# Batch 1's normed tiles beside the second attention stage: turned by transposing transfers of SyncE instead of TensorE and a copy on ScalarE

## The chip, the cores and the metric

The kernel runs on the 8 cores of one Trainium2 chip. Each core computes 2 of the 16 batches with the same program, and no core talks to another. The metric is the device time of the slowest core, in microseconds (us), as the median of several executions. A page of the profile and a trace come from one further execution, and show its slowest core, core 4.

## The reference

A trunk of two layers over `x` (16 x 2048 x 1024, float32). The change lies in the even layer's first step: the RMSNorm, and the projections that read its result.

```python
def rms_norm(x, g):
    return x * rsqrt(mean(x * x, -1) + EPS) * g

for i in range(2):
    h = rms_norm(x, pre_norm_g[i])
    if i % 2 == 0:      # even: block-sparse attention (4 heads of 128) beside a causal pooling mixer
        z = h @ w_in    # q, k, v, gate of attention, pooling input, gate of pooling
        q, k = rope_partial(q), rope_partial(k)
        att  = moba_attention(q, k, v) * silu(ga)      # 8 blocks of 256 keys, own block and top 3
        pool = multiscale_pool(pu, pool_w, pool_scale) * silu(gb)
        y = concat([att, pool]) @ w_out
    else:               # odd: diagonal state-space layer beside a convolution module
        y = odd_mixer(h, ...)
    x = x + rms_norm(y, post_norm_g[i])
```

## The kernel before, in words

A core holds one batch's normed input turned around, `hT` (128 channels x 8 channel blocks x 2048 positions, bf16), since TensorE contracts over partitions. A batch's 2048 positions come in 16 tiles of 128. For tile `tt` of batch `b`: SyncE loads `x` into one of three buffers `xb` (item `xl`); in item `nrm` ScalarE squares it and sums (its elementwise output is a scrap written to `hb[tt % 2]`), VectorE adds the epsilon, GpSimd takes the power, and VectorE writes the normed tile as bf16 into `hb[tt % 2]`; in item `tr` TensorE turns the tile with eight 128x128 transposes against an identity into a PSUM bank, and ScalarE copies it into `hT` (L1261). There are two `hb` buffers, so `nrm` of tile `tt + 2` waits until tile `tt` has been turned.

The even layer runs in units `u` = 0 to 3: unit `u` is batch `u // 2` and one pair of heads. The projections of a unit (`qk`, `V`, `ga`, `pu`, `gb`, each eight or sixteen matmuls, in four chunks `c` of 512 positions), the turning of the rotary part (`rot`), the pooling (`win`, `pm`) and the statistics (`st`, `bias`, `gate`, `selT`) are computed beside the attention of the unit before it. Attention of a unit is 40 steps; step `n` is `S` (scores on TensorE into `pS`, then the exponential on ScalarE, L1422) and `PV` (the product with V into `pXY` and the row sums into `pZ`, after that exponential). After steps 3, 11, 23 and 39 a group of query rows ends: ScalarE copies `pXY` to `XYs`, VectorE copies `pZ` to `Zs` and takes reciprocals (`rz`), and GpSimd multiplies and hands the result to SyncE for a store to `mix` (item `ao`). The next `PV` waits for both copies.

Batch 1's 16 tiles are normed and turned beside the attention of unit 1, the second attention stage, because unit 2 is the first to project batch 1. The order of all work is one list, `SCHED`, made by `schedule()`: every engine, SyncE's queue among them, walks through this list and executes its own part of each item in order. `attention_items` spreads the side items over the 40 steps by their costs in `COST` (a projection 8, `tr` 3, `gap` 6), so that each step gets an equal share. Items in `NEEDS_BANK` take the next of three PSUM banks in turn. `made(it)` waits until TensorE has finished an item, `taken(it)` until its bank was read.

SyncE's queue holds the loads of `x`, the rope tables (`cs`), four transfers of 32 partitions for each rotated or copied part of q and k (L803, from `prep` to `buf`), and the stores of `pm` and `ao`. A load `xl(i)` waits on `n_hb`, that is until `nrm(i - 3)` has written its `hb`.

Of the kernel before, what the change touches and what calls it, by code (L numbers as in the profile page):

```python
# [85 lines left out]
def proj_items(u, normed):  # L86
    b = u // 2
    lead = []
    if normed:
        lead = [("nrm", b, 0), ("nrm", b, 1)] if b == 0 else []  # L90
        for tt in range(4):
            lead.append(("tr", b, tt))
            if b or tt < 2:
                lead.append(("nrm", b, tt + 2))
            if b and tt < 3:
                lead.append(("gap", b, tt))
    chunks = []
    for c in range(3):
# [9 lines left out]
        if normed:  # L108
# [6 lines left out]
            for i in (3, 2, 1, 0):  # L115
                tt = 4 * c + 4 + i
                ins = [("tr", b, tt)]
# [256 lines left out]
def build():  # L374
# [36 lines left out]
    with ExitStack() as top:  # L411
# [3 lines left out]
        def sem(name):  # L415
# [122 lines left out]
        q_sq, q_stm, q_dv, q_pl, q_bias, k_sum, k_bar, g_sel = [  # L538
            sem(k) for k in ("q_sq", "q_stm", "q_dv", "q_pl", "q_bias", "k_sum", "k_bar", "g_sel")]
# [8 lines left out]
        cb_u, cb_s = sem("cb_u"), sem("cb_s")  # L548
        cb_st = [sem("cb_st0"), sem("cb_st1")]
# [9 lines left out]
        v_mm, v_p, v_a, v_w, v_cw, y_mm, y_out, c_mm, c_cp, c_sq, c_st, l_c = [  # L559
            sem(k) for k in ("v_mm", "v_p", "v_a", "v_w", "v_cw", "y_mm", "y_out", "c_mm", "c_cp", "c_sq", "c_st", "l_c")]  # L560
# [14 lines left out]
        def room(e, it):  # L575
            if TURN[it]:
                e.wait_ge(r_free[BANK[it]], TURN[it])

# [187 lines left out]
        with nc.Block() as block:  # L766
            @block.sync
            def _(e):
                e.dma_start(out=gv[:], in_=pre_g[0:1, :].partition_broadcast(128)).then_inc(n_g, 16)
                for it in SCHED:  # L770
# [20 lines left out]
                    elif k in ("qk", "rot"):  # L791
# [165 lines left out]
            def _(e):  # L957
                e.wait_ge(s_id, 32)
                for it in SCHED:
# [11 lines left out]
                    elif k in ("qk", "ga", "pu", "gb"):  # L971
# [44 lines left out]
                    elif k == "bias":  # L1016
                        u = it[1]
                        e.wait_ge(q_stm, u + 1)
# [3 lines left out]
                    elif k == "gate":  # L1022
                        u = it[1]
                        e.wait_ge(k_bar, u + 1)
# [200 lines left out]
            def _(e):  # L1225
                for it in SCHED:
# [24 lines left out]
                    elif k == "nrm":  # L1251
# [3 lines left out]
                        if i >= 2:  # L1255
                            made(e, ("tr", (i - 2) // 16, (i - 2) % 16))
# [36 lines left out]
                    elif k == "yb":  # L1293
                        b, m, c = it[1:]
                        made(e, it)
                        if (b, m, c) == (0, 0, 0):
                            e.wait_ge(l_c, 1)
# [11 lines left out]
                    elif k == "n1":  # L1309
# [5 lines left out]
                        else:  # L1315
                            made(e, ("tr", 1, 14 + i))
# [116 lines left out]
                    elif k == "out":  # L1433
# [6 lines left out]
                        else:  # L1440
                            made(e, ("tr", 1, 14 + hf))
# [3 lines left out]
            def _(e):  # L1445
# [4 lines left out]
                for it in SCHED:  # L1450
                    k = it[0]
                    if k == "nrm":
# [5 lines left out]
                        if i >= 2:  # L1458
                            made(e, ("tr", (i - 2) // 16, (i - 2) % 16))
# [81 lines left out]
                    elif k == "st":  # L1541
                        u, c = it[1:]
                        made(e, it)
                        if u and c == 0:
                            e.wait_ge(q_stm, u)
                            e.wait_ge(k_bar, u)
# [3 lines left out]
                    elif k == "statm":  # L1550
                        u = it[1]
                        taken(e, ("st", u, 3))
                        if u:
                            made(e, ("bias", u - 1))
                        e.tensor_tensor(out=statm[:].rearrange("p (a c) -> p a c", a=4), in0=stat[:].unsqueeze(1).broadcast_to([128, 4, 4]),
                                        in1=mask4[:].unsqueeze(2).broadcast_to([128, 4, 4]), op=ALU.mult).then_inc(q_stm, 1)
# [11 lines left out]
                    elif k == "kbar":  # L1568
# [4 lines left out]
                        e.tensor_scalar(out=kbar[:], in0=kb32[:], scalar1=1.0 / 256, scalar2=None, op0=ALU.mult).then_inc(k_bar, 1)  # L1573
# [405 lines left out]
```

## Time and profile before

| | |
|---|---|
| median of 3 runs | 1650.8 us (1650.37 to 1661.73) |
| the profiled execution: time | 1658.13 us |
| its span on core 4, the slowest | 1656.6 us (other cores 1631.5 to 1654.2) |
| TensorE busy on core 4 | 1395.9 us (84%) |
| VectorE, ScalarE, GpSimd busy | 907.1, 713.3, 428.6 us |
| the second attention stage in that trace | about 345 to 482 us |

The span runs from the first to the last instruction of a core; 1.5 us of the profiled execution's time lie around it. Busy shares are means over stages with different limits: what matters here is the stretch of the second attention stage.

### The profile page before, as it was taken

What the parts mean: (1) busy time and instruction counts of PE and PEld (TensorE: products, weight loads), DVE (VectorE), ACT (ScalarE), POOL (GpSimd) and SP (SyncE); (2) the same over time, 40 slices, a digit from 0 to 9 for tenths busy, and PEclk for the clock granted to TensorE, in tenths of its full rate; (3) what the DMA queues carried; (4) which work ended last, traced back from release to release, by engine and by line L of the source; (5) the groups of instructions that cost most, each with busy time, mean ns of one, the idle gap of its engine ahead of it and who ended that gap; (6) DMA issues with size and microseconds to landing.
All of it is one profiled execution on the core that took longest, in us unless ns stands there. A gap on an engine that the chain in (4) does not pass through costs nothing.

```text
span 1656.6 us, 26864 instructions; the slowest of 8 cores (1631.5 to 1656.6 us)
## 1 busy us (share of the span) xinstructions
PE 1395.9 (84%) x7672; PEld 654.4 (40%) x7672; DVE 907.1 (55%) x1451; ACT 713.3 (43%) x1174; POOL 428.6 (26%) x506
## 2 busy tenths in 40 slices
PE   3678899969999999868798998756999878788696
PEld 1334444334434443333344334323555334444242
DVE  2464443255435432467456666663666667676843
ACT  2555344546654445446332333551323623223522
POOL 2222242433122424222244322220000400113223
PEclk9677899979999999889799999987999989899998
DMA  9366633583243212566464534869886776899368
GB/s 197 111 130 156 140 76 65 99 163 100 89 122 75 64 33 55 132 197 213 139 142 115 140 122 132 249 204 205 234 239 177 217 223 175 213 228 207 110 106 123
DMA packets 175710, 244.96 MB, mean 148 GB/s; under 512 B 22952, under 2 KB 124072, under 8 KB 174928
## 3 DMA queue, kind: packets, MB, share of 16 engines
q1 hardware_dynamic: 119520, 151.13, 29.6%
q0 software_dynamic: 19696, 45.96, 18.8%
q10 hardware_dynamic: 36352, 46.15, 10.0%
q8 instruction: 67, 1.10, 0.3%
q14 instruction: 75, 0.61, 0.1%
HBM read 181.36 MB, written 87.85 MB: 163 GB/s over the span
## 4 chain that ended last, share of the span: by engine, by line
PE 54%; DVE 13%; issue 11%; DMA 10%; ACT 5%; POOL 3%; ACTq 2%; DVEq 1%; SPq 0%; POOLq 0%
PE pR L982 14%; PE pR L1127 11%; DMA buf<-cs 4%; PE pXY L1084 4%; PE pR L1107 4%; PE pS L1056 4%; PE pR L994 3%; DMA out<-prep 2%; DVE buf L697 2%; PE pZ L1087 1%; PE pZ L1127 1%; PE pS L1061 1%; PE pXY L1187 1%; DVE Zs L1609 1%; DMA XYs<-c_iota 1%
## 5 line engine op out<-in xcount | busy, mean ns | idle before, releaser
L982 PE MATMUL pR<-hT,Wr 128*128 128x512 bf16 x1280 | 325.1, 405 | 24.1 <-ACT prep L1273 6.3
L1127 PE MATMUL pR<-hT,buf 128*128 128x512 bf16 x1120 | 267.4, 391 | 20.0 <-DVE t L1683 12.0
L1422 ACT ACTIVATE PTt<-pS,biasb 128x1024 bf16<-128x1024 f32 (+3 forms) x160 | 157.7, 986 | 154.2 <-PE pS L1061 94.8
L982 PEld LDWEIGHTS pR<-hT,Wr 128*128 128x128 bf16 x1280 | 124.8, 103 | 182.4 <-issue 94.7
L1127 PEld LDWEIGHTS pR<-hT,buf 128*128 128x128 bf16 x1120 | 109.8, 100 | 148.0 <-issue 40.1
L1279 ACT ACTIVATE tb<-pR 128x512 f32<-128x512 f32 x120 | 71.3, 596 | 139.2 <-PE pR L982 68.9
L1812 POOL TENSOR_TENSOR ul<-ul 128x526 f32<-128x526 f32 (+3 forms) x80 | 88.8, 1110 | 145.8 <-ACT ul L1404 115.9
L1848 POOL TENSOR_TENSOR ost<-ost,half 128x1 f32<-128x1 f32 x64 | 38.6, 602 | 314.6 <-DVE ost L1634 279.4
L1107 PE MATMUL pR<-Wr 128*128 128x512 bf16 x352 | 89.5, 406 | 21.4 <-DVE prep L1630 18.9
L1084 PE MATMUL pXY<-PTt,buf 128*64 128x512 bf16 (+3 forms) x640 | 92.3, 367 | 10.9 <-ACT PTt L1422 10.9
L1442 ACT ACTIVATE prep<-pR 128x512 bf16<-128x512 f32 x82 | 48.8, 596 | 121.5 <-PE pR L1107 114.1
L1056 PE MATMUL pS<-buf 128*128 128x512 bf16 (+3 forms) x320 | 88.6, 359 | 0.0
L1696 DVE TENSOR_TENSOR pvs<-pS,buf 128x512 f32<-128x512 f32 x64 | 43.9, 686 | 64.0 <-PE pS L1168 63.3
L1107 PE MATMUL pR<-Wr,hT 128*128 128x512 bf16 x304 | 74.6, 395 | 5.2 <-DVE hT L1751 5.2
L1836 POOL TENSOR_TENSOR XYs<-XYs,Zs 128x512 f32<-128x512 f32 x32 | 42.3, 1342 | 123.1 <-DVE Zs L1609 123.1
L994 PE MATMUL pR<-Wr,hT 128*128 128x256 bf16 x512 | 65.3, 285 | 8.0 <-DVE buf L1499 7.8
L1460 DVE SCALAR_TENSOR_TENSOR hb<-xb,nst,gv 128x1024 bf16<-128x1024 f32 x32 | 45.2, 1412 | 39.9 <-POOL nst L1797 39.1
L1512 DVE SCALAR_TENSOR_TENSOR t<-tb,pR 128x512 bf16<-128x512 f32 x32 | 22.0, 686 | 78.3 <-ACT tb L1279 78.3
L1658 DVE SCALAR_TENSOR_TENSOR hb<-prep,nst,ul 128x1024 bf16<-128x1024 f32 x32 | 41.1, 1285 | 38.8 <-POOL nst L1861 38.8
L1107 PEld LDWEIGHTS pR<-Wr 128*128 128x128 bf16 x352 | 34.7, 103 | 65.3 <-issue 35.1
L1903 POOL TENSOR_TENSOR lnt<-buf,lmean 128x1024 f32<-128x1024 bf16 x6 | 14.2, 2365 | 176.1 <-DVE lmean L1718 167.4
L994 PEld LDWEIGHTS pR<-Wr,hT 128*128 128x128 bf16 x512 | 51.2, 102 | 21.6 <-issue 12.4
(278 smaller groups left out, 2487.1 us busy)
## 6 DMA issues: line engine op xcount, KB each, us to landing
xb<-x SPq DMA_DIRECT2D x64, 512.0 KB, 5.6
buf<-mat ACTq DMA_DIRECT2D x64, 320.0 KB, 4.8
out<-prep SPq DMA_DIRECT2D x32, 512.0 KB, 3.7
buf<-cs ACTq DMA_DIRECT2D x128, 128.0 KB, 5.5
Wr<-e_w POOLq DMA_DIRECT2D x40, 256.0 KB, 9.0
prep<-c_rope SPq DMA_DIRECT2D x16, 512.0 KB, 4.8
buf<-prep SPq DMA_DIRECT2D x256, 32.0 KB, 2.3
Wr<-mix SPq DMA_DIRECT2D x8, 1024.0 KB, 7.9
```

The costliest lines, as they stand in the source:

```text
L982: ins = e.matmul(rb(it), lhsT=w[:, q, :], rhs=hT[:, q, c * 512:(c + 1) * 512], start=(q == 0), stop=(q == 7))
L994: ins = e.matmul(rb(it)[:, hf * 256:(hf + 1) * 256], lhsT=hT[:, q, t * 128:(t + 1) * 128], rhs=w[:, q, :], start=(q == 0), stop=(q == 7))
L1056: ins = e.matmul(pS[:, h * 512 + off:(h + 1) * 512], lhsT=qkU[u % 2][:, 2 + h, kt * 128:(kt + 1) * 128], rhs=qkU[u % 2][:, h, q0:q1], star ...
L1084: e.matmul(pXY[64 * h:64 * h + 64, x * 512 + off:(x + 1) * 512], lhsT=Vu[u % 2][:, kt, h * 128 + x * 64:h * 128 + x * 64 + 64], rhs=p[:, h ...
L1107: ins = e.matmul(rb(it), lhsT=src[:, q, lo:lo + 128], rhs=wo[hf][:, q, :], start=(q == 0), stop=(q == 7))
L1127: ins = e.matmul(rb(it), lhsT=w1[n % 8][:, q, :], rhs=hT[:, q, c * 512:(c + 1) * 512], start=(q == 0), stop=(q == 7))
L1279: e.activation(out=tb[m % 2][:], in_=rb(it), func=AF.Tanh, scale=0.5).then_inc(t_done, 1)
L1422: e.activation(out=PT[g % 2][:, :, off:512], in_=pS[:, :].rearrange("p (h t) -> p h t", h=2)[:, :, off:512], func=AF.Exp, scale=scale, bia ...
L1442: e.activation(out=prep[:, 4096 + 512 * hf:4608 + 512 * hf], in_=rb(it), func=AF.Square, scale=1.0 / 32, accum_out=ost[:, col:col + 1]).th ...
L1460: e.scalar_tensor_tensor(out=hb[tt % 2][:], in0=xb[i % 3][:], scalar=nst[:, 3 * i + 2:3 * i + 3], in1=gv[:], op0=ALU.mult, op1=ALU.mult).t ...
L1696: e.tensor_tensor(out=p, in0=vbank, in1=cst1[n % 5], op=ALU.mult).then_inc(v_p, 1)
L1812: ins = e.tensor_tensor(out=lev[lv % 2][:, lo:528], in0=src[:, lo:528], in1=src[:, lo - sh:528 - sh], op=ALU.add)
```

## The change

The turning of batch 1's 16 tiles becomes item `trd`. TensorE and ScalarE have no part in it. SyncE issues one transposing transfer for each tile, from `hb[tt % 2]` straight into the tile's 128 columns of `hT`, and it counts on one of two new semaphores `n_ht`, by the tile's parity. `turned(tt)` waits until the transfer has landed. The squares of `nrm` on ScalarE and the normed write on VectorE (from tile 2 of batch 1 on) and the first projection of each chunk of unit 2 on TensorE now wait for that. For tile 0 SyncE also waits until TensorE has done `selT` of unit 1, after which nothing reads the old `hT`. `trd` is in neither `COST` nor `NEEDS_BANK`, so the side items are spread anew over the steps and the banks of the items behind go round differently. Batch 0 keeps `tr`. The merging of `q_stm` and `k_bar` into `q_km`, and of `l_c` into `l_dv`, frees semaphores for `n_ht` and waits for the same instructions as before.

```diff
@@ proj_items
-            lead.append(("tr", b, tt))
+            lead.append(("trd" if b else "tr", b, tt))
...
-                ins = [("tr", b, tt)]
+                ins = [("trd" if b else "tr", b, tt)]
@@ build
+        n_ht = [sem("n_ht0"), sem("n_ht1")]
...
+        def turned(e, tt):
+            e.wait_ge(n_ht[tt % 2], 16 * (tt // 2 + 1))
@@ sync
+                    elif k == "trd":
+                        tt = it[2]
+                        e.wait_ge(n_hb, 17 + tt)
+                        if tt == 0:
+                            made(e, ("selT", 1))
+                        e.dma_start_transpose(out=hT[:, :, tt * 128:(tt + 1) * 128], in_=hb[tt % 2][:]).then_inc(n_ht[tt % 2], 16)
@@ tensor, first projection of a chunk
-                                taken(e, ("tr", u // 2, tt))
+                                if u:
+                                    turned(e, tt)
+                                else:
+                                    taken(e, ("tr", 0, tt))
@@ scalar and vector, nrm
-                        if i >= 2:
-                            made(e, ("tr", (i - 2) // 16, (i - 2) % 16))
+                        if i >= 18:
+                            turned(e, i - 18)
+                        elif i >= 2:
+                            made(e, ("tr", 0, i - 2))
```

SyncE's queue at the start of the second attention stage, before: the two stores of the first stage's last group (`ao`), then four loads of `x`, then the first part of q and k.

```order
L814 DMA mix<-ast0 128x512 [waits a_out]
L814 DMA mix<-ast1 128x512 [waits a_out]
L779 DMA xb0<-x 128x1024 [waits n_hb]
L779 DMA xb1<-x 128x1024 [waits n_hb]
L779 DMA xb2<-x 128x1024 [waits n_hb]
L779 DMA xb0<-x 128x1024 [waits n_hb]
```

The same place now, up to the same transfer:

```order
L824 DMA mix<-ast0 128x512 [waits a_out]
L824 DMA mix<-ast1 128x512 [waits a_out]
L814 DMA_TRANSPOSE hT<-hb0 128x8x128 [waits n_hb,sd_mm]
L783 DMA xb0<-x 128x1024 [waits n_hb]
L814 DMA_TRANSPOSE hT<-hb1 128x8x128 [waits n_hb]
L783 DMA xb1<-x 128x1024 [waits n_hb]
L814 DMA_TRANSPOSE hT<-hb0 128x8x128 [waits n_hb]
L783 DMA xb2<-x 128x1024 [waits n_hb]
L814 DMA_TRANSPOSE hT<-hb1 128x8x128 [waits n_hb]
L783 DMA xb0<-x 128x1024 [waits n_hb]
```

The four transposing transfers stand behind the stores, and each load of `x` now stands between two of them; each of these loads waits for the normed tile that is made after the transfer ahead of it.

SyncE's queue at the rotary part of unit 2's first chunk (tile 4 of batch 1), before:

```order
L803 DMA buf0<-prep 32x512 [waits r_free1,a_s]
L803 DMA buf0<-prep 32x512 x3
L790 DMA prep<-c_rope 128x1024 [waits r_free1]
L779 DMA xb1<-x 128x1024 [waits n_hb]
```

And now:

```order
L807 DMA buf0<-prep 32x512 [waits r_free0,a_s]
L807 DMA buf0<-prep 32x512 x3
L794 DMA prep<-c_rope 128x1024 [waits r_free0]
L814 DMA_TRANSPOSE hT<-hb0 128x8x128 [waits n_hb]
L783 DMA xb1<-x 128x1024 [waits n_hb]
```

Tile 4's transfer stands behind the transfers of `rot` and the rope table. ScalarE at the same place, before (L1257 is the square of `nrm`, L1261 the copy of `tr`, L1432 the copy of `pXY`, L1422 the exponential):

```order
L1422 ACTIVATE PTt<-pS,biasb1 128x2x128 [waits a_s,a_pv]
L1273 ACTIVATE prep<-pR 128x512 [waits sd_mm,qd1]
L1432 ACTIVATE XYs<-pXY 128x1024 [waits a_pv,a_out]
L1422 ACTIVATE PTt<-pS,biasb1 128x1024 [waits a_s,a_pv]
L1261 ACTIVATE hT<-pR 128x8x128 [waits sd_mm]
L1257 ACTIVATE hb0,nst<-xb1 128x1024 [waits x_ld1,sd_mm]
L1273 ACTIVATE prep<-pR 128x512 [waits sd_mm,qd2]
```

And now:

```order
L1288 ACTIVATE prep<-pR 128x512 [waits sd_mm,qd1]
L1437 ACTIVATE PTt<-pS,biasb1 128x2x128 [waits a_s,a_pv]
L1272 ACTIVATE hb0,nst<-xb1 128x1024 [waits x_ld1,n_ht0]
L1288 ACTIVATE prep<-pR 128x512 [waits sd_mm,qd2]
L1447 ACTIVATE XYs<-pXY 128x1024 [waits a_pv,a_out]
L1437 ACTIVATE PTt<-pS,biasb1 128x1024 [waits a_s,a_pv]
```

The copy into `hT` is gone; the square of tile 6 now waits for the landing of tile 4's transfer (`n_ht0`), and it stands ahead of the `pXY` copy and of step 4's exponential instead of behind them.

## Rows read from the trace of the kernel before

**Rows 1.** Span and mean granted TensorE clock of the slowest core.

```profile
core 4: 1656.6 us, clock 0.921
```

**Rows 2.** Stretches of core 4: busy time (count) of PE, PEld, DVE, ACT, POOL; clock; DMA share; GB/s.

```profile
345.00:365.00 20.00, 10.01 (x90) 5.77 (x87) 11.52 (x33) 11.02 (x16) 6.95 (x8) 0.76 0.98 170
...
375.00:395.00 20.00, 20.00 (x139) 10.21 (x134) 10.39 (x16) 13.51 (x20) 8.86 (x10) 1.00 0.37 114
...
345.00:482.00 137.00, 121.09 (x808) 56.49 (x804) 69.14 (x115) 86.28 (x117) 42.01 (x48) 0.95 0.43 113
```

**Rows 3.** Waits of PE, 345 to 482 us: us in total, times, longest.

```profile
PE pR L969 <- DVE hb L1460: 7.2, 1, 7.2
PE pR L982 <- DVE prep L1491: 2.8, 2, 2.5
```

**Rows 4.** Timeline of PE around the start of the second attention stage: start, us, instruction.

```profile
341.06 3.62 PE L982 MATMUL pR<-hT,Wr 128*128 128x512 bf16 x8
...
350.69 1.06 PE L969 MATMUL pR<-identb,hb 128*128 128x128 bf16 x16
...
361.98 1.01 PE L969 MATMUL pR<-identb,hb 128*128 128x128 bf16 x8 [7.21 <-DVE hb L1460]
...
367.07 1.89 PE L982 MATMUL pR<-hT,Wr 128*128 128x512 bf16 x8 [1.37 <-ACT hT L1261]
```

**Rows 5.** Timeline of PE in the stage, 375 to 390 us.

```profile
375.82 3.62 PE L982 MATMUL pR<-hT,Wr 128*128 128x512 bf16 x16
379.37 0.62 PE L1084 MATMUL pXY<-PTt,buf 128*64 128x512 bf16 x4
...
380.14 0.61 PE L1056 MATMUL pS<-buf 128*128 128x512 bf16 x2
380.58 1.91 PE L994 MATMUL pR<-Wr,hT 128*128 128x256 bf16 x16
...
388.97 0.61 PE L969 MATMUL pR<-identb,hb 128*128 128x128 bf16 x8
389.51 0.62 PE L1084 MATMUL pXY<-PTt,buf 128*64 128x512 bf16 x4
```

**Rows 6.** Timeline of ACT, 372 to 376 us.

```profile
372.12 1.02 ACT L1432 ACTIVATE XYs<-pXY 128x1024 f32<-128x1024 f32 x1
373.04 1.11 ACT L1422 ACTIVATE PTt<-pS,biasb 128x1024 bf16<-128x1024 f32 x1
374.04 1.03 ACT L1261 ACTIVATE hT<-pR 128x1024 bf16<-128x1024 bf16 x1
374.94 1.07 ACT L1257 ACTIVATE hb<-xb 128x1024 bf16<-128x1024 f32 x1
```

**Rows 7.** Timelines of POOL, ACT and DVE, 357 to 368 us.

```profile
357.47 2.26 POOL L1842 TENSOR_TENSOR ast<-XYs,buf 128x512 bf16<-128x512 f32 x2
```

```profile
364.96 0.19 ACT L1257 ACTIVATION_READ_ACCUMULATOR hb<-xb 128x1 f32 x1
```

```profile
366.27 1.28 DVE L1460 SCALAR_TENSOR_TENSOR hb<-xb,nst,gv 128x1024 bf16<-128x1024 f32 x1 [0.87 <-POOL nst L1797]
```

**Rows 8.** Timeline of SyncE's issuing (SPq), 358 to 378 us.

```profile
358.69 1.43 SPq L814 DMA_DIRECT2D mix<-ast  x2
...
372.34 4.97 SPq L803 DMA_DIRECT2D buf<-prep  x8
```

**Rows 9.** DMA issues, 340 to 482 us: count, KB each, median us from issue to landing.

```profile
xb<-x SPq DMA_DIRECT2D x14, 512.0 KB, 4.0
buf<-prep SPq DMA_DIRECT2D x51, 32.0 KB, 1.9
```

**Rows 10.** The same from the page, whole span.

```profile
xb<-x SPq DMA_DIRECT2D x64, 512.0 KB, 5.6
...
Wr<-e_w POOLq DMA_DIRECT2D x40, 256.0 KB, 9.0
```

More of the change, by code:

```diff
@@ L537, in build @@
         ast_s = [sem(f"ast_s{i}") for i in range(2)]
-        q_sq, q_stm, q_dv, q_pl, q_bias, k_sum, k_bar, g_sel = [
-            sem(k) for k in ("q_sq", "q_stm", "q_dv", "q_pl", "q_bias", "k_sum", "k_bar", "g_sel")]
+        q_sq, q_dv, q_pl, q_bias, k_sum, q_km, g_sel = [
+            sem(k) for k in ("q_sq", "q_dv", "q_pl", "q_bias", "k_sum", "q_km", "g_sel")]
         a_s, a_p, a_pv, xy_out, z_out, rz_done, a_mul, a_out = [
@@ L558, in build @@
         mt_ld = [sem(f"mt_ld{i}") for i in range(5)]
-        v_mm, v_p, v_a, v_w, v_cw, y_mm, y_out, c_mm, c_cp, c_sq, c_st, l_c = [
-            sem(k) for k in ("v_mm", "v_p", "v_a", "v_w", "v_cw", "y_mm", "y_out", "c_mm", "c_cp", "c_sq", "c_st", "l_c")]
+        v_mm, v_p, v_a, v_w, v_cw, y_mm, y_out, c_mm, c_cp, c_sq, c_st = [
+            sem(k) for k in ("v_mm", "v_p", "v_a", "v_w", "v_cw", "y_mm", "y_out", "c_mm", "c_cp", "c_sq", "c_st")]
         yst_s = [sem("yst_s0"), sem("yst_s1")]
@@ L1017, in _ @@
                         u = it[1]
[L1018 removed]
+                        e.wait_ge(q_km, 2 * u + 1)
                         e.wait_ge(s_ini, 6)
@@ L1023, in _ @@
                         u = it[1]
-                        e.wait_ge(k_bar, u + 1)
+                        e.wait_ge(q_km, 2 * u + 2)
                         room(e, it)
@@ L1315, in _ @@
                         else:
-                            made(e, ("tr", 1, 14 + i))
+                            turned(e, 14 + i)
                         e.activation(out=hb[tt % 2][:], in_=yv[tt % 2], func=AF.Square, scale=1.0 / 32, accum_out=nst[:, 3 * i:3 * i + 1]).then_inc(n1_sq, 1)
@@ L1440, in _ @@
                         else:
-                            made(e, ("tr", 1, 14 + hf))
+                            turned(e, 14 + hf)
                         e.activation(out=prep[:, 4096 + 512 * hf:4608 + 512 * hf], in_=rb(it), func=AF.Square, scale=1.0 / 32, accum_out=ost[:, col:col + 1]).then_inc(o_sq, 1)
@@ L1457, in _ @@
                         e.wait_ge(n_rs, i + 1)
-                        if i >= 2:
-                            made(e, ("tr", (i - 2) // 16, (i - 2) % 16))
+                        if i >= 18:
+                            turned(e, i - 18)
+                        elif i >= 2:
+                            made(e, ("tr", 0, i - 2))
                         e.scalar_tensor_tensor(out=hb[tt % 2][:], in0=xb[i % 3][:], scalar=nst[:, 3 * i + 2:3 * i + 3], in1=gv[:], op0=ALU.mult, op1=ALU.mult).then_inc(n_hb, 1)
@@ L1572, in _ @@
                             made(e, ("gate", u - 1))
-                        e.tensor_scalar(out=kbar[:], in0=kb32[:], scalar1=1.0 / 256, scalar2=None, op0=ALU.mult).then_inc(k_bar, 1)
+                        e.tensor_scalar(out=kbar[:], in0=kb32[:], scalar1=1.0 / 256, scalar2=None, op0=ALU.mult).then_inc(q_km, 1)
                     elif k == "gate":
@@ L1664, in _ @@
                             e.wait_ge(g_ld, 32)
-                            e.tensor_scalar(out=glubh[:], in0=glub[:, 4:8], scalar1=0.5, scalar2=None, op0=ALU.mult).then_inc(l_c, 1)
+                            e.tensor_scalar(out=glubh[:], in0=glub[:, 4:8], scalar1=0.5, scalar2=None, op0=ALU.mult)
                         if c % 2 == 1:
```

7 lines of the change are left out of this document (3 added, 4 removed).

## The prediction, made before the changed kernel was run

> **What bounds the kernel now.** The granted clock and span of the cores come first: the profiled execution's slowest core is core 4 with a span of 1656.6 us [rows 1], 1.5 us under that execution's time of 1658.13 us. The median of the three timed runs is 1650.8 us, so I work out a difference in the trace and add it to 1650.8. Faster or slower by less than 1% (16.5 us) is about what a measurement of this kernel cannot tell from no change.
>
> Next, the table of stretches [rows 2]. Over the second attention stage (345 to 482 us) TensorE is busy 121.1 of 137 us. Half of its idle time, 10.0 us, lies in the first 20 us; from 375 to 395 us it is busy all the time at the full clock, while ScalarE is busy 13.5 of 20 us. So after its start the stage is bound by TensorE, and ScalarE has room, but not much: it stands between every score and its product. The waits say what the start waits for: one wait of 7.2 us of the transposes for `hb` [rows 3]. All else that TensorE waits for in the stage is small, the largest 2.8 us.
>
> The timeline of TensorE shows the order of events at the start: tiles 0 and 1 are turned at 350.69, tile 2 only at 361.98 after that wait, and the first projection of batch 1 starts at 367.07 [rows 4]. The tile was late because GpSimd takes the power for `nrm` behind the two multiplications of `ao`, which end at 357.47 + 2.26 = 359.73 [rows 7].
>
> **What is removed.** On TensorE, 16 times eight transposes. One tile's eight take 389.51 - 388.97 = 0.54 us until the next matmul starts [rows 5]; in other places 0.45, so I take 0.5. The 12 tiles behind the start give 12 x 0.45 = 5.4 us, all of it on the path, since TensorE is the bound there; the four at the start are ahead of the point that I compare below and are counted with it. On ScalarE 16 copies go, 374.94 - 374.04 = 0.90 us apart each [rows 6], 14.4 us in all. They lay in ScalarE's free time; they are worth no more than the small waits of TensorE in the stage, 137 - 121.1 - 10.0 = 5.9 us [rows 2], and I credit 3 us of them.
>
> The Trainium skill ("TensorE: Matmul & The Clock Gate", section "Part 4: PE-mode transpose") gives about 275 ns for one 128x128 transpose in a kernel. By that figure the 128 transposes would be worth an estimated 35 us, enough to turn the sign of this forecast. The row decides against it: eight in a line take 0.54 us, some 68 ns each, because they overlap [rows 5].
>
> **What is added: the landing time L.** Sixteen transposing transfers of 256 KB, from SBUF to SBUF. The trace has no such transfer, so I bound L, the time from issue to landing. Transfers of 32 KB from SBUF to SBUF land in 1.9 us, loads of 512 KB in 4.0 us in this stretch [rows 9] and in 5.6 us over the whole kernel [rows 10]. Size lies between them, so I take L = 3 us and keep 1.9 and 5.6 as ends. It can't be a gain in itself, since a transfer has no negative time; what it displaces was priced above. A longer one is a rival.
>
> The Trainium skill ("Advanced Engine Details and Errata", section "X-Bar Transpose (TRN2)") states that transposing transfers are as fast as regular ones; by that L is near these rows, no run so far shows it, and the sum would be the one below.
>
> **The start of the stage.** SyncE's queue now decides. The two stores of `ao` stand ahead of tile 0's transfer, and their issue ends at 358.69 + 1.43 = 360.1 us [rows 8], 9.4 us after TensorE had turned tile 0 [rows 4]. Then the loads between the transfers close a ring. Transfer of tile 0 lands; ScalarE squares tile 2 (1.07 us and the read of the sum, 1.15 together); from the end of that read, 365.15, to the end of the normed write, 366.27 + 1.28 = 367.55, pass 2.4 us [rows 7]; only then can SyncE issue the load that waits for this tile (about 0.6 us of its queue, 4.97 / 8 [rows 8]), and only behind it the transfer of tile 1. With 0.2 us for handing over, each round costs L + 4.35. The fourth transfer lands at 360.1 + 3 x (L + 4.35) + L = 373.15 + 4L, and the first projection starts then. Before it started at 367.07. Loss: 6.1 + 4L, which is **18.1 us at L = 3**. TensorE has only steps 0 to 2 of attention in that time, and nothing covers it.
>
> **Later in the stage.** Here the price depends on who comes first to a tile, SyncE or ScalarE. ScalarE's square of tile tt + 2 stands right behind `trd(tt)` in the list, and behind that square stand the next exponential and, after step 3 and 23, the copy of `pXY`, for which TensorE's next `PV` waits. On TensorE eight projection matmuls take 3.55 / 2 = 1.78 us, the `PV` of a step 380.14 - 379.37 = 0.77, its scores 0.44, some 0.3 more where a mask is added [rows 5].
> - Tile 4. Counted from the start of `qk(2,0,1)`: ScalarE has copied it at 2.5; SyncE issues its four transfers and the four of `rot` in 4.97 us [rows 8], from about 2.8 to 7.8, then the rope table, 0.6; the transfer goes out at 8.4 and lands at 8.4 + L. The square (1.04), the copy of q and k (0.5), the copy of `pXY` (0.92) and the exponential (1.11) follow [rows 6], and `PV` of step 4 can start at 12.15 + L. TensorE is ready for it after two more projections at 7.0. Stall: 5.15 + L.
> - Tile 8, also behind `rot`: two steps and two projections later; `PV` of step 13 at 11.25 + L against 8.5. Stall 2.75 + L.
> - Tile 12, behind `rot`, with one projection as cover: 10.3 + L against 5.3. Stall 5.0 + L.
> - Tile 13, behind the four transfers of `qk(2,2,3)`: goes out at 5.1; 8.85 + L against 6.45. Stall 2.4 + L.
> - Tiles 6, 9, 10 and 11: SyncE is held by the load behind the tile before it, or by one set of four transfers; by the same counting L - 1.8, L - 1.0, L - 0.5 and L - 2.0.
> - Tiles 5 and 7: SyncE arrives early, no stall. Tiles 14 and 15: no square stands behind them, and TensorE has a projection and a step as cover. Nothing.
>
> At L = 3 the first four cost 8.15 + 5.75 + 8.0 + 5.4 = **27.3 us**. The second four come to 6.7 us; they hang on differences of a microsecond, so I take half, **3.4 us**. VectorE and GpSimd are held along with ScalarE, as they take their parts of `nrm` in the same order: the copy of `pZ` behind tiles 4 and 13 comes at about the time of the exponential, and adds nothing more.
>
> **The clock.** From 345 to 365 us, where TensorE is idle half the time, the granted clock is 0.76; from 375 on it is 1.00 [rows 2]. Eight projection matmuls take 3.62 us at the lower level of 1.2 GHz [rows 4], and half of 3.62 at the full 2.4 GHz [rows 5]. The longer idle stretch at the start should put one such group more at the lower level: 2 us.
>
> **The sum.** 18.1 + 27.3 + 3.4 + 2 - 5.4 - 3 = 42 us: **1693 us**. Each microsecond of L counts 4 + 4 + 2 = 10: at L = 1.9 it is 31 us (1682), at L = 5.6 it is 68 us (1719).
>
> **Rivals.**
> - *Long transfers.* The transposing transfer is no plain one, and takes as long as the slowest group of this size, 9.0 us for 256 KB [rows 10]. For it: DMA is 98% busy from 345 to 365 us [rows 2], the very time of the first transfers, and SyncE's queue may be held while it issues one. Against it: those 9.0 us are loads from HBM on GpSimd's queue. 42 + 6 x 10 = 102 us: 1753. The Trainium skill ("VectorE: DVE Perf Modes", section "The three transpose paths") gives 1309 ns for a single 128x128 transpose by transfer; eight of them one after another would be an estimated 10.5 us, and this rival's size, so by that page it deserves its chance.
> - *Only the start costs.* SyncE is ahead of ScalarE everywhere else, because ScalarE's copies come later than I count, or the stalls fall into idle time that is there anyway. 18.1 + 2 - 5.4 - 3 = 12 us: 1663, within 1%. Against it: behind `rot` SyncE has eight issues of 0.6 us that nothing shortens [rows 8].
> - *Covered, a little faster.* The mechanism is the freed time: ScalarE loses 14.4 us of copies, TensorE 16 x 0.5 = 8 us. It would need transfers that land before the square asks, at the start as well. It decides where 6.1 + 4L turns to nothing, and that is at no positive L, so the ring at the start would have to be shorter than counted, with SyncE's stores of `ao` out of the way. Then 8 us go, and 3 of small waits: 1640, still within 1%. Faster by over 1% would need 16.5 us, more than TensorE loses in all; only ScalarE's copies as the true bound could give it, and TensorE's 20.00 of 20 us busy [rows 2] speak against that.
> - *It does not do what it says* in one way: if the transfers were cut into many small ones on SyncE's queue, everything behind them would be late; that is the first rival again.
>
> **Chances.** Forecast (L from 1.9 to 5.6, stalls as counted) 0.68, long transfers 0.12, only the start 0.13, covered 0.07. The likeliest is the forecast, 1693 us. Its own range is 1682 to 1719, and with the stalls half-counted down to 1672. The range of 8 in 10 reaches toward the third case below and slightly above L = 5.6: 1663 to 1722. Slower by over 1%: 0.68 + 0.12 + 0.02 = 0.82; within 1%: 0.15; faster by over 1%: 0.03.
>
> **What would show it.** In the trace after: the first projection of batch 1 (before at 367.07) at about 385 us, with TensorE idle before it, and the transfers of tiles 0 to 3 about 7.4 us apart; ScalarE's squares waiting for a DMA, longest behind tiles 4, 8 and 12; TensorE waiting at `PV` for ScalarE's exponential four times by 5 to 8 us; the median landing of the transposing transfer near 3 us; no L969 and no L1261 after 350 us; no change before 345 us, and from the third attention stage on only a shift. I am wrong if the transfers lie closer together than L + 4 us at the start, if the `PV` waits are missing, or if L is outside 1.9 to 5.6 us.

## The result, and the profile after

The changed kernel takes **1738.26 us** (median of 6 runs, 1733.46 to 1745.75); the kernel before took 1651.55 us in the same measurement. The ratio is **1.0511, interval 1.0481 to 1.0540**: 87 us slower. The forecast was 1693 us, with a range from 1663 to 1722, so the result lies outside it. The direction is as forecast and the waits are of the kind that it named; the size is about twice the forecast. Executions disturbed by a lower clock on one half of the chip are left out of all ratios here.

The profiled execution took 1738.04 us. Its slowest core is now core 2. This is the line that answers to [rows 1]:

```profile
core 2: 1736.5 us, clock 0.905
```

Lines have moved by some ten to fifteen: the transposing transfer is L814 on SyncE, a load of `x` L783, the parts of q and k L807, the stores of `ao` L824; on ScalarE the square of `nrm` is L1272 and the exponential L1437; on TensorE the projection is L995, the scores L1069 and `PV` L1097. First the stretches of the stage, with the columns of [rows 2]:

```profile
345.00:390.00 45.00, 5.34 (x39) 2.56 (x38) 10.45 (x15) 7.70 (x11) 6.91 (x8) 0.56 0.64 104
390.00:560.00 170.00, 108.00 (x555) 44.95 (x567) 56.48 (x77) 59.00 (x83) 34.40 (x38) 0.81 0.32 82
```

In the first 45 us TensorE works for 5.3 us. In the next 170 us it is busy for 108 us, at a granted clock of 0.81, where the stage had 0.95 before [rows 2]. No engine is now near its bound in the stage; it is made of waits. Which ones, the waits of TensorE and of ScalarE from 345 to 570 us tell (us in total, times, longest), against [rows 3]:

```profile
PE pXY L1097 <- ACT PTt L1437: 62.5, 9, 23.5
PE pXY L1097 <- DVE Zs L1620: 18.1, 2, 10.5
PE pR L995 <- DMA hT<-hb: 18.0, 2, 13.1
```

```profile
ACT hb L1272 <- DMA hT<-hb: 105.7, 13, 15.2
```

The 7.2 us for `hb` have gone. In their place TensorE waits 98.6 us in these three rows, and 80.6 of them at `PV`, for ScalarE's exponential or VectorE's copy of the row sums. ScalarE in turn waits 105.7 us, 13 times, at a square for the landing of a transposing transfer. Who is late is thus read in the second fence, not in the first: TensorE names the exponential, and the exponential stands behind the square. The transfers themselves (durations of the issue on SyncE in ns, then who waits, then issue to landing):

```profile
L814 SPq DMA_TRANSPOSE hT<-hb x16: 1237/1265/2145, 356.8 to 556.7; - x16
...
DMA to landing us min/median/max: 3.0/4.2/7.8
```

The median landing is 4.2 us, between the bounds from [rows 9] and [rows 10], but above the 3 us that the sum took. Here is SyncE's queue at the start of the stage (start, us, instruction), which answers to [rows 8], and then the same queue at tile 4 and at tile 9:

```profile
355.23 1.43 SPq L824 DMA_DIRECT2D mix<-ast  x2
356.81 2.15 SPq L814 DMA_TRANSPOSE hT<-hb  x1
368.40 0.35 SPq L783 DMA_DIRECT2D xb<-x  x1
368.86 1.24 SPq L814 DMA_TRANSPOSE hT<-hb  x1
376.97 0.34 SPq L783 DMA_DIRECT2D xb<-x  x1
377.40 1.24 SPq L814 DMA_TRANSPOSE hT<-hb  x1
385.32 0.33 SPq L783 DMA_DIRECT2D xb<-x  x1
385.75 1.24 SPq L814 DMA_TRANSPOSE hT<-hb  x1
393.90 0.33 SPq L783 DMA_DIRECT2D xb<-x  x1
397.12 5.36 SPq L807 DMA_DIRECT2D buf<-prep  x8
402.58 0.52 SPq L794 DMA_DIRECT2D prep<-c_rope  x1
403.20 1.28 SPq L814 DMA_TRANSPOSE hT<-hb  x1
...
471.25 1.44 SPq L824 DMA_DIRECT2D mix<-ast  x2
472.78 2.41 SPq L807 DMA_DIRECT2D buf<-prep  x4
475.29 1.27 SPq L814 DMA_TRANSPOSE hT<-hb  x1
```

The ring is there to be seen: the second to fourth transfers start 8.5 and 8.4 us apart, each right behind a load of `x`. At tile 4 the transfer stands behind `rot`'s 5.36 us and the rope table, as counted. At tile 9 two stores of `ao` stand ahead of it, and these the prediction had not counted. TensorE at the same places (in brackets the idle time before, and what ended it), against [rows 4]:

```profile
345.94 0.49 PE L1051 MATMUL pR<-identb,selb 128*64 128x128 bf16 x6 [0.94 <-DVE rp L1557]
...
375.42 0.85 PE L1097 MATMUL pXY<-PTt,buf 128*64 128x384 bf16 x4 [23.49 <-ACT PTt L1437]
...
390.42 1.44 PE L995 MATMUL pR<-hT,Wr 128*128 128x512 bf16 x3 [13.08 <-DMA hT<-hb]
...
412.05 1.06 PE L1097 MATMUL pXY<-PTt,buf 128*64 128x512 bf16 x4 [10.54 <-DVE Zs L1620]
...
461.37 1.06 PE L1097 MATMUL pXY<-PTt,buf 128*64 128x512 bf16 x4 [7.85 <-ACT PTt L1437]
...
481.24 1.06 PE L1097 MATMUL pXY<-PTt,buf 128*64 128x512 bf16 x4 [10.23 <-ACT PTt L1437]
...
526.99 0.64 PE L1097 MATMUL pXY<-PTt,buf 128*64 128x256 bf16 x4 [9.61 <-ACT PTt L1437]
543.93 1.06 PE L1097 MATMUL pXY<-PTt,buf 128*64 128x512 bf16 x4 [7.52 <-DVE Zs L1620]
559.99 6.35 PE L995 MATMUL pR<-hT,Wr 128*128 128x512 bf16 x16 [4.90 <-DMA hT<-hb]
```

From `selT` of unit 1 (L1051 above) to the first projection of batch 1 it is now 390.42 - 345.94 = 44.5 us; before it was 367.07 - 349.40 = 17.7, with this `selT`:

```profile
349.40 0.50 PE L1038 MATMUL pR<-identb,selb 128*64 128x128 bf16 x6 [0.93 <-DVE rp L1540]
```

That is **26.8 us** at the start. The ten idle times behind it, from tile 4 on, sum to **59.4 us**: the six shown, and 1.64, 3.49, 1.06 and 2.60 at tiles 5, 6, 10 and 11. Together 86.2 us of waits. But waits are not all. The stretch from that first projection to `selT` of unit 2, before and now, with the columns of [rows 2]:

```profile
367.07:523.33 156.26, 149.93 (x960) 67.13 (x961) 73.28 (x127) 91.83 (x122) 43.00 (x53) 0.99 0.35 96
```

```profile
390.42:614.90 224.48, 159.31 (x848) 66.11 (x865) 74.98 (x126) 81.07 (x111) 43.49 (x53) 0.85 0.33 78
```

It is 68.2 us longer. TensorE is idle for 58.8 us more, which is the ten waits, and busy for 9.4 us **more**, although the transposes of twelve tiles have gone from it: the granted clock fell from 0.99 to 0.85. (Some 17 matmul records are missing in the trace now.) With the start the stage has grown by 95.0 us in this pair of traces; over all eight cores the median from one `selT` to the other grows from 174.9 to 265.4 us, by 90.5. The spans of the pair differ by only 79.9 us, because core 2 now is 15.1 us shorter outside the stage than core 4 was (3.5 ahead of it, 11.6 behind). So the loss lies in this one stage.

### The profile page after: what moved, and what is told of

Same layout as the page of the kernel before. It is cut to its first block, busy times and chain, and to the rows that moved or that the text cites. A ratio compares the mean times of both kernels' runs of the same rounds, so it can differ in the third digit from the quotient of the medians.

```text
span 1736.5 us, 26430 instructions; the slowest of 8 cores (1714.8 to 1736.5 us)
## 1 busy us (share of the span) xinstructions
PE 1383.1 (80%) x7400; PEld 646.1 (37%) x7544; DVE 908.2 (52%) x1451; ACT 697.9 (40%) x1158; POOL 429.1 (25%) x506
## 2 busy tenths in 40 slices
DMA packets 192605, 249.14 MB, mean 143 GB/s; under 512 B 39848, under 2 KB 140968, under 8 KB 191824
## 4 chain that ended last, share of the span: by engine, by line
PE 47%; DMA 14%; DVE 13%; issue 12%; ACT 5%; POOL 4%; SPq 2%; ACTq 2%; DVEq 1%; POOLq 0%
PE pR L995 13%; PE pR L1140 10%; DMA buf<-cs 4%; PE pXY L1097 3%; DMA hT<-hb 3%; DMA out<-prep 3%; PE pR L1120 3%; PE pS L1069 3%; PE pR L1007 3%; DVE buf L701 2%; PE pZ L1140 1%; DVE Zs L1625 1%; PE pZ L1100 1%; PE pS L1074 1%; PE pXY L1200 1%
## 5 line engine op out<-in xcount | busy, mean ns | idle before, releaser
L995 PE MATMUL pR<-hT,Wr 128*128 128x512 bf16 x1242 | 325.6, 412 | 42.6 <-DMA hT<-hb 18.0
L1140 PE MATMUL pR<-hT,buf 128*128 128x512 bf16 x1090 | 261.7, 388 | 21.6 <-DVE t L1699 13.8
L1437 ACT ACTIVATE PTt<-pS,biasb 128x1024 bf16<-128x1024 f32 (+3 forms) x160 | 157.4, 984 | 162.2 <-PE pS L1074 96.4
L995 PEld LDWEIGHTS pR<-hT,Wr 128*128 128x128 bf16 x1280 | 126.8, 104 | 203.7 <-issue 121.7
L1097 PE MATMUL pXY<-PTt,buf 128*64 128x512 bf16 (+3 forms) x640 | 94.2, 373 | 90.2 <-ACT PTt L1437 71.9
L1120 PE MATMUL pR<-Wr 128*128 128x512 bf16 x328 | 82.8, 401 | 21.6 <-DVE prep L1646 19.9
L1069 PE MATMUL pS<-buf 128*128 128x512 bf16 (+3 forms) x293 | 84.3, 363 | 4.7 <-issue 4.7
L1097 PEld LDWEIGHTS pXY<-PTt,buf 128*64 128x64 bf16 x640 | 24.1, 110 | 148.1 <-issue 147.8
L1272 ACT ACTIVATE hb<-xb 128x1024 bf16<-128x1024 f32 x32 | 33.7, 1053 | 110.2 <-DMA hT<-hb 105.7
L1813 POOL TENSOR_TENSOR nst<-nst,half 128x1 f32<-128x1 f32 x32 | 17.6, 551 | 234.5 <-DVE nst L1471 234.3
L1471 DVE TENSOR_SCALAR nst<-nst 128x1 f32<-128x1 f32 x32 | 4.8, 151 | 134.6 <-ACT hb L1272 134.5
L1120 PE MATMUL pR<-Wr,hT 128*128 128x512 bf16 x280 | 65.5, 379 | 0.4
```

What stands on the lines that cost most here:

```text
L995: ins = e.matmul(rb(it), lhsT=w[:, q, :], rhs=hT[:, q, c * 512:(c + 1) * 512], start=(q == 0), stop=(q == 7))
L1069: ins = e.matmul(pS[:, h * 512 + off:(h + 1) * 512], lhsT=qkU[u % 2][:, 2 + h, kt * 128:(kt + 1) * 128], rhs=qkU[u % 2][:, h, q0:q1], star ...
L1097: e.matmul(pXY[64 * h:64 * h + 64, x * 512 + off:(x + 1) * 512], lhsT=Vu[u % 2][:, kt, h * 128 + x * 64:h * 128 + x * 64 + 64], rhs=p[:, h ...
L1120: ins = e.matmul(rb(it), lhsT=src[:, q, lo:lo + 128], rhs=wo[hf][:, q, :], start=(q == 0), stop=(q == 7))
L1140: ins = e.matmul(rb(it), lhsT=w1[n % 8][:, q, :], rhs=hT[:, q, c * 512:(c + 1) * 512], start=(q == 0), stop=(q == 7))
L1437: e.activation(out=PT[g % 2][:, :, off:512], in_=pS[:, :].rearrange("p (h t) -> p h t", h=2)[:, :, off:512], func=AF.Exp, scale=scale, bia ...
```

## The experiments

Two theories stand against each other. **Place in the queues:** the transfers are bad only because of where each is issued (behind stores, loads and `rot`), and because ScalarE's square stands right behind the item. **The transfer itself:** an operation of 4 us in place of one of 0.5 us costs this wherever it stands. A third, smaller one: the new spreading of side items, since `trd` has no cost, does part of it. Each timed kernel ran against the kernel before on the same chip; ratios are to the kernel before, and a per cent is 16.5 us.

**The spreading alone** (the kernel before, with `tr` of batch 1 at no cost in the plan).

```diff
-    return COST.get(it[0], 0)
+    return 0 if it[:2] == ("tr", 1) else COST.get(it[0], 0)
```

> The kernel before, with the cost of batch 1's tr items set to 0, so that the side items are spread over the steps of the second attention stage as after; TensorE and ScalarE still turn the tiles. Theory (the loss is the wait for the transfers, ring and queue): no change, 1643 to 1660 us, and the first projection of batch 1 some 17 to 20 us after selT, as before. Rival (the new spreading crowds some steps and makes a good part of the 87 us): 1670 us or more.

1653.93 us, ratio 1.0014 (0.9989 to 1.0039). The spreading by itself costs nothing that can be told from the noise (0.4% at most). The new round of the banks is not in this run; it is in the early order below, as are the merged semaphores.

**Loads of `x` behind the next transfer.** SyncE's own order of the list is changed, and nothing else.

```diff
+def sync_order():
+    out = list(SCHED)
+    for tt in range(14):
+        x = ("xl", 21 + tt)
+        out.remove(x)
+        k = out.index(("trd", 1, tt + 1)) + 1
+        out[k:k] = [x]
+    return out
...
-                for it in SCHED:
+                for it in SYNC:
```

> The changed kernel; on SyncE each load of x between two transfers moves behind the next transfer, nothing else. Theory (a transfer waits behind a load that waits for the tile made after the transfer before it): at the start two of the four rounds fall away, the first projection comes some 15 us earlier, and tiles 6, 7, 10 and 11 lose their small stalls of 1 to 3.5 us: 1713 to 1723 us. Rival (the landing time alone counts, since every square waits for a transfer anyhow): within 5 us of 1738.

1720.89 us, ratio 1.0417 (1.0394 to 1.0440): 1% or about 16 us better than the change. Tiles 0 and 1 now go out together, and SyncE is through with both at 357.15:

```profile
350.77 6.38 SPq L827 DMA_TRANSPOSE hT<-hb  x2
362.05 0.34 SPq L796 DMA_DIRECT2D xb<-x  x1
362.49 1.22 SPq L827 DMA_TRANSPOSE hT<-hb  x1
```

The first projection comes 30.1 us behind `selT` (370.02 - 339.91) instead of 44.5. The load in the ring was the larger half of the start's cost, and the large waits at the later tiles stayed: 10.35, 6.91, 10.26, 9.12 and 6.22 us at tiles 4, 8, 9, 12 and 13. Of the small ones those of tiles 6 and 10 went.

**Four normed buffers.** To let two tiles be in flight more, half of the third `x` buffer each serves as a third and a fourth `hb`, which leaves two buffers for `x`; loads stand behind the transfers.

```diff
+        hb4 = [hb[0][:], hb[1][:]] + [xb[2][:, 512 * i:512 * (i + 1)].bitcast(BF16) for i in range(2)]
...
-                        if i >= 18:
-                            turned(e, i - 18)
+                        if i >= 20:
+                            turned(e, i - 20)
```

> The changed kernel with four buffers for normed tiles in batch 1 (two of them in the third x buffer, so that x has two there) and each load of x behind the next transfer but never ahead of a tile it waits for. A square waits for the transfer four tiles before it. The transfers are the same sixteen. Theory (the loss is ScalarE's wait for a transfer just issued): the waits of ScalarE and of PV vanish, 1645 to 1665 us, of which some 5 us are TensorE's wait for tile 15 behind the stores of ao. Rival (the transfers themselves are costly, by holding SyncE 1.2 us each and loading the DMA engines): 1680 us or more.

1699.14 us, ratio 1.0281 (1.0244 to 1.0317). Far above what was expected, and **inconclusive**: ScalarE's wait for `hT` is gone, but the buffer that I took away from `x` is waited for in its place (31.5 us, four times).

```profile
ACT hb L1300 <- DMA xb<-x: 31.5, 4, 16.3
```

TensorE itself waited 24.4 us for two transfers. The run shows only that the squares need not wait for the landing; it does not price more buffers.

**Stores of `ao` behind the transfer** of tiles 0, 5, 9 and 14, by the same means.

```diff
+    for ao, tt in ((("ao", 0, 3), 0), (("ao", 1, 0), 5), (("ao", 1, 1), 9), (("ao", 1, 2), 14)):
+        out.remove(ao)
+        k = out.index(("trd", 1, tt)) + 1
+        out[k:k] = [ao]
```

> The changed kernel; on SyncE the stores of ao of the last group of unit 0 and of the first three of unit 1 move behind the transfers of tiles 0, 5, 9 and 14. Theory (the stores wait for VectorE's reciprocals and GpSimd, which are themselves behind the stalled nrm, and hold the transfers): at the start 5 to 7 us less, at tile 9 about 7, at 5 and 14 together 5: 1715 to 1725 us. Rival (the stores were only there while SyncE would have waited anyway, as the prediction had it): within 5 us of 1738.

1728.89 us, ratio 1.0453 (1.0406 to 1.0500): 0.6%, some 10 us, below the change, and about half of what was hoped. The interval overlaps that of the change (1.0481 to 1.0540), so the total alone doesn't prove a gain; the trace shows what the edit did. Tile 9's wait fell from 10.23 us to 2.10:

```profile
469.62 0.62 PE L1109 MATMUL pXY<-PTt,buf 128*64 128x512 bf16 x4 [2.10 <-ACT PTt L1449]
```

The 1.64 us of tile 5 went, and the last wait fell from 4.90 to 3.05. In all, the waits behind the start sum to 45.8 us instead of 59.4. But the start gained nothing (44.1 us from `selT` to the projection). The first transfer was issued 7 us earlier and held SyncE all that time, landing after 15.2 us:

```profile
349.49 7.05 SPq L826 DMA_TRANSPOSE hT<-hb  x1
356.64 1.10 SPq L836 DMA_DIRECT2D mix<-ast  x2
```

Counted from `selT`, it landed as late as in the change, after some 18.6 us. In [rows 2] the DMA engines are 98% busy in just this stretch.

**Each transfer right behind its tile.** `nrm` of tile `tt` is done long before the place of `trd(tt)` in the list. SyncE issues the transfer of `tt` behind the load `xl(19 + tt)`, which waits for the same `nrm` and so costs no new wait. All 16 tiles go by transfer, with two `hb` buffers, as in the change.

```diff
+    for tt in range(1, 16):
+        t = ("trd", 1, tt)
+        out.remove(t)
+        k = out.index(("trd", 1, 0) if tt == 1 else ("xl", 19 + tt)) + 1
+        out[k:k] = [t]
```

> The changed kernel, two buffers as before; on SyncE the transfer of tile tt (from 2 on) stands directly behind the load of x that waits for this tile, so ahead of the transfers of rot and q and k, of the rope table and of the stores of ao; tile 1 directly behind tile 0. Theory (the big stalls of PV come from transfers that are issued late on SyncE, so that ScalarE, VectorE and GpSimd stand in nrm): the start is that of the run with the loads behind (about 30 us from selT to the first projection), the waits of PV behind tiles 4, 8, 9, 12 and 13 and the one of the projection for tile 15 go, some 45 us of TensorE's waits: 1665 to 1682 us. Rival (a landing time of 4.2 us stalls each square whatever SyncE does): over 1700 us.

Ratio **1.0028** (0.9995 to 1.0062; undisturbed times 1654.35 to 1667.02 us), better than expected: not to be told from the kernel before (1 us faster to 10 us slower), and 80 us faster than the change. The rows of the transfers and of ScalarE's wait:

```profile
L827 SPq DMA_TRANSPOSE hT<-hb x16: 1242/1264/4456, 350.4 to 465.9; - x16
...
DMA to landing us min/median/max: 4.2/5.3/8.2
```

```profile
ACT hb L1285 <- DMA hT<-hb: 24.8, 4, 15.6
```

The same 16 transfers with **longer** landings (5.3 us) cost at most 10 us against the kernel before. ScalarE waits 4 times for 24.8 us instead of 13 times for 105.7. TensorE is back in the state of [rows 2] behind the start, busy 73.46 of 80 us at the full clock:

```profile
400.00:480.00 80.00, 73.46 (x436) 31.23 (x443) 43.84 (x58) 45.37 (x62) 25.59 (x29) 1.00 0.51 130
```

This rules out the theory that the transfer as such costs what the change cost, and with it the spreading, the banks and the semaphores, which are those of the change. The start still pays (waits of 15.86 and 7.74 us before the first projection).

**The two halves of the change apart.** Tiles 0 to 3, those of the start, stay with TensorE and ScalarE, and the other 12 go by transfer, in the change's own order; then the reverse.

```diff
+def by_dma(b, tt):
+    return b == 1 and tt >= 4
...
-                ins = [("trd" if b else "tr", b, tt)]
+                ins = [("trd" if by_dma(b, tt) else "tr", b, tt)]
```

> The changed kernel with tiles 0 to 3 turned by TensorE and ScalarE, the other 12 by transfers in the changed kernel's order. Theory (the start is a ring of transfer, nrm and load that costs 27 us): 1738 - 27 = 1711, 1705 to 1717 us, the later stalls as in the changed kernel. Rival (the stalls later grow when the start is shorter, since the DMA jam meets them): 1720 us or more.

> The changed kernel with only tiles 0 to 3 turned by transfers, tiles 4 to 15 by TensorE and ScalarE. Theory (the parts add): 1651 + 27 = 1678, 1672 to 1686 us. Rival (the lower clock after the long idle stretch costs more beyond the start): 1690 us or more.

Twelve later tiles alone: 1710.03 us, ratio 1.0339 (1.0313 to 1.0365), or 56 us. The first four alone (`tt < 4`): 1686.37 us, ratio 1.0195 (1.0164 to 1.0226), or 32 us. The first is within its expectation, the second at its upper edge (1686). The two sum to 5.3%, close to the 5.1% of the whole change, so there are two costs that do not hide one another. With the four alone TensorE waits once, in the very place of the forecast's ring:

```profile
385.28 3.50 PE L1004 MATMUL pR<-hT,Wr 128*128 128x512 bf16 x8 [39.69 <-DMA hT<-hb]
```

**The start on TensorE, the others early.** Both findings put together: tiles 0 to 3 as in the kernel before, the other 12 by transfer right behind their tiles (`for tt in range(4, 16)` in the order above, with `by_dma` as above). This kernel was run twice:

> The run before it with tiles 0 to 3 turned by TensorE and ScalarE as in the kernel before, so 12 transfers, each issued as early as its tile is made. Theory: the start is as before (17 to 20 us from selT to the first projection), TensorE gains 12 x 0.45 us, so 1645 to 1662 us. Rival (transfers cost where they overlap with the other traffic, or the shift of work costs): 1670 us or more.

> The kernel of the run with early transfers and tiles 0 to 3 on TensorE once more, for its interval against the kernel before. Theory: twelve tiles' transposes (12 x 0.45 us of TensorE) and small waits behind ScalarE's copies come free and nothing stalls: 1640 to 1648 us, 0.2 to 0.7% under the kernel before. Rival (its single undisturbed time of 1642.6 was luck): within 0.1% of the kernel before.

The first time a single undisturbed execution gave 1642.58 us. The second time six gave **1642.56 us** (1640.92 to 1647.25), ratio **0.9949 (0.9930 to 0.9967)**: faster than the kernel before by half a per cent, about 8 us, and than the change by more than 5%. The gain is under the 1% that the prediction took as the limit of what can be told, but the interval excludes no change. In the traces the stage is 4.5 us shorter than before (170.4 against 174.9, medians of eight cores). TensorE's longest wait that is left is the 7.2 us of [rows 3], the others are small, and ScalarE waits 0.2 us in all for `hT`:

```profile
PE pR L999 <- DVE hb L1499: 7.2, 1, 7.2
PE pXY L1119 <- ACT PTt L1459: 4.5, 6, 1.7
PE pXY L1119 <- DVE Zs L1642: 2.0, 1, 2.0
```

**The price of a landing, doubled in both orders.** Every transfer is issued twice, the second when the first has landed, so that each tile takes two landings: once in the change's order, once in the early one.

```diff
+                        for n in range(2):
+                            if n:
+                                e.wait_ge(n_ht[tt % 2], 32 * (tt // 2) + 16)
+                            e.dma_start_transpose(out=hT[:, :, tt * 128:(tt + 1) * 128], in_=hb[tt % 2][:]).then_inc(n_ht[tt % 2], 16)
```

> The changed kernel, with each transposing transfer issued a second time once the first has landed (same source and target), and turned waits for the second, so that the landing time of some 4.3 us counts twice; SyncE's order as changed. Theory (late transfers, nothing covers them): each microsecond of landing time costs about 10 to 13 in the sum, 1738 + 4.3 x 12 = 1790, 1778 to 1800 us. Rival (queue order alone sets the loss, the landing time is partly covered): 1765 us or less.

> The same doubling on the run with early transfers (all 16 tiles by transfer). Theory (issued when its tile is made, a transfer is covered by the 8 us until ScalarE asks, save at the start, where two rounds of the ring grow by 4.3 us each): 1655 + 9 plus some stalls where the cover runs out, 1662 to 1685 us, so less than half of what the doubling costs in the late order. Rival (the landing time costs wherever it stands): as much as there, 40 us or more.

Change's order: 1787.58 us, ratio 1.0813 (1.0788 to 1.0838), 49 us over the change. SyncE's queue shows a round of the start, and the squares' wait grew from 105.7 to 151.1 us:

```profile
367.26 6.03 SPq L817 DMA_TRANSPOSE hT<-hb  x2
378.80 0.34 SPq L783 DMA_DIRECT2D xb<-x  x1
379.23 6.06 SPq L817 DMA_TRANSPOSE hT<-hb  x2
```

```profile
ACT hb L1275: 151.1, 14
...
DMA to landing us min/median/max: 3.0/3.0/10.5
```

Early order: 1693.13 us, ratio 1.0251 (1.0229 to 1.0273), 2.2% or some 37 us over the early order with single transfers. That is above the expectation (less than half of the late order's 49) and close to the rival's 40: behind the start the early order makes a single landing nearly free, but a landing twice as long costs three quarters of what it costs in the late order. Some 10 of the 37 us lie at the start (41.7 us from `selT` to the projection instead of 32.0), and ScalarE's wait for landings grew from 24.8 to 58.5 us. The run is not clean, since SyncE waits for the first landing itself and so also delays the transfers and loads behind:

```profile
365.58 6.53 SPq L830 DMA_TRANSPOSE hT<-hb  x2
...
372.83 6.28 SPq L830 DMA_TRANSPOSE hT<-hb  x2
```

## Why the prediction had the direction and half of the size

**The steps that failed.** The largest is the term for the stalls behind the start: 27.3 + 3.4 = 30.7 us in the sum, 59.4 in the trace, because L was put at 3 us instead of 4.2, four counted stalls were halved, and stores of `ao` ahead of three transfers were put at nothing. Next is the clock: 2 us in the sum, some 16.6 in the trace. Third is the start, 18.1 against 26.8, by L alone.

**What bounds the kernel.** TensorE bound the stage, and ScalarE had room; the new bound is the path of handing over, transfer, square, exponential, `PV`. It was named, and the trace shows it. From the third attention stage on there is only a shift, as said: from `selT` of unit 2 to that of unit 3 it is 150.3 us, before 150.0. L969 and L1261 have gone for batch 1.

**The start, 6.1 + 4L.** The form holds to a tenth of a microsecond: with the landings as measured, 7.8, 4.4, 4.2 and 4.4, it is 6.1 + 20.8 = 26.9 us against 26.8 in the trace; transfers were to be L + 4.35 apart, and are 8.4 apart at an L of 4.2. The four tiles alone cost 1.95%, 32 us. Of the 8.7 us over the forecast all is landing time: 3 x 1.3 for the three that take 4.3, and 4.8 for the first, which was issued while the DMA engines were full. That condition was in [rows 2], and the prediction named it, but only under the rival of long transfers.

**The later tiles, 30.7 us forecast, 59.4 measured.** Its parts failed in different ways.
- *Tiles 4, 8, 12 and 13, the 27.3.* At 4.2 us of landing the formulas give 9.4, 7.0, 9.2 and 6.6; measured 10.5, 7.9, 9.6 and 7.5. The counting of who comes first held; the size of L took 4.8 us, and 3.4 are left over.
- *Tiles 6, 9, 10 and 11, taken at half.* L - 1.8, L - 1.0, L - 0.5 and L - 2.0 sum to 11.5 us at 4.2; measured are 3.5, 10.2, 1.1 and 2.6. **To halve what had been counted was wrong**: the counting gave the truth for tiles 6 and 11 within about a microsecond, too much for tile 10, and too little for tile 9.
- *Tile 9.* Too little by 7 us, because two stores of `ao` stand ahead of its transfer on SyncE. Those stores come late themselves: GpSimd's multiplications wait for VectorE's reciprocals, which stand behind the normed write of `nrm`, and that waits for the stalled square. With the stores moved behind, the wait was 2.10 us at a landing of some 3.1 (the transfer starts at 463.70, the square that waits for it at 466.84), just the L - 1.0 that was written. So the omitted queue entries are the cause of this wait; this is shown, not only argued.
- *Tiles 5, 14 and 15, the "nothing".* Measured 1.6 us at tile 5 and 4.9 before the projection that needs tiles 14 and 15. Stores of `ao` stand here too. Moving them took all of tile 5's wait and 1.9 us off the last one.

**The landing time L.** It was taken as 3 us between 1.9 and 5.6, and is 4.2. The bounds held and the choice by size did not: a transposing transfer of 256 KB lands as late as a plain load of 512 KB (4.0 us in [rows 9]). At 10 us for each microsecond this is 12 us. The doubling gives a check. With it the transfers at the start lie 11.97 us apart (367.26 to 379.23) instead of 8.4, so the second landing adds 3.6 us for each tile, and it cost 49 us in all: 13.6 for each microsecond, not 10. With all four small stalls counted in full the working's own formulas give 12; the remaining 6 of the 49 us are not resolved.

On the Trainium skill's rule in "Advanced Engine Details and Errata", section "X-Bar Transpose (TRN2)", that transposing transfers are as fast as regular ones, the landings agree only roughly: 4.2 us for 256 KB, where loads of 512 KB take 4.0 [rows 9] and the plain 256 KB transfers of SyncE have medians of 2.4 to 3.7 us in the same trace, at other places of the kernel. SyncE's time to issue differs more: 1.27 us against 0.34.

**The gains, 5.4 + 3, and the clock, 2.** The early order of all 16 transfers has the same matmuls behind the start as the change, and as many of them recorded. From its first projection to `selT` of unit 2:

```profile
371.50:525.23 153.73, 142.75 (x848) 61.66 (x866) 75.13 (x126) 81.49 (x111) 43.68 (x53) 0.98 0.50 117
```

Against the 149.93 us of the kernel before, TensorE is busy for 7.2 us less: the 5.4 us credited were there, in the change too. Against this run the change's matmuls take 159.31 - 142.75 = 16.6 us longer, at a clock of 0.85 instead of 0.98. **The forecast put the lower clock at 2 us, for one group at the start; it lasted through most of the stage**. Where the waits went the clock came back with them. The 3 us for small waits are hardly to be seen: apart from the ten waits TensorE is idle for 5.7 us behind the start, before for 6.3.

**The rivals.** "Long transfers" gave 1753 us, nearer to the result than the forecast, but for another reason: its landing of 9 us is not there, and though each transfer moves some thousand small packets, it holds SyncE's queue for 1.27 us only. "Only the start costs" falls by the 3.4% of the later twelve. "Covered" was said to be at no positive landing time; this stays true of the start in the change's order, while the twelve others can be covered, by another order of SyncE's queue.

**What the sum lacked.** The trace's stage is 95.0 us longer, the sum had 42.4. Of the 52.6 us between them: 8.7 at the start; 4.8 + 3.4 at the four large stalls; 14.0 at the four small ones (17.4 measured against 3.4, of it 7 by the stores); 6.5 at tiles 5 and 15; 14.6 of clock; 2.4 of credited small waits. TensorE's credit came out 1.8 larger. The medians of the times differ by 86.7 us, 8.3 less than the stage of this pair of traces.

**What stays open.** Why the rest of the kernel is shorter in the trace after; what more `hb` buffers would give if `x` kept its three; how the 32 us of the first four tiles divide into the 27.9 us between `selT` and the projection and some 4 more.

## What to carry to other kernels

When an operation of an engine becomes a transfer, do not leave it at the old operation's place: issue it right behind what makes its input, and see that the next writer of its buffer stands as far behind as it can. With each wait that is added, walk through every entry that stands ahead of it in the issuing queue, stores too, and ask who makes them ready. A short counted stall is not to be discounted because it is short; the short ones, and the queue entries not counted ahead of them, made some two fifths of this error. And idle time of TensorE is not the whole price of a wait: the matmuls between the waits ran at a lower clock, which was more than a quarter of the error.

## What the runs showed of the hardware

- A transposing transfer of a 128 x 1024 tile of bf16, from SBUF to SBUF, landed in 3.0 to 7.8 us (median 4.2), and in 4.2 to 8.2 (median 5.3) when more transfers ran beside it. One that was issued into fully busy DMA engines took 15.2 us.
- Its issue held SyncE for 1.24 to 1.27 us in the median, against 0.34 for a plain load, and for 2.15 and 7.05 us at the start of the stage, where the DMA engines were fully busy. There an earlier issue did not mean an earlier landing.
- The same matmuls took 159.3 us at a granted clock of 0.85, with TensorE waiting again and again, and 142.8 us at 0.98.
- It moves small packets: those under 512 bytes rose from 22952 to 39848 in the whole kernel, by 1056 for each of the 16 transfers.
